# The norm's small matmuls later in each block of keys and values, and a first block that splits x before squaring it

## The chip, the cores and the metric

The kernel runs as one program on the 8 cores of one Trainium2 chip. Each core computes 256 of the 2048 output tokens and loads the keys and values it needs for itself; the cores exchange nothing. The metric is the device time in microseconds (us) of the slowest core. Each core has a matrix engine (TensorE, "PE" in the profile, its weight loads "PEld"), a vector engine (VectorE, "DVE"), ScalarE ("ACT"), GpSimd ("POOL") and SyncE ("SP"), which issues most DMAs. Every engine works through its own list of instructions in order and waits on semaphores for the others.

## What is computed

One layer of a transformer-like block on x of 2048 tokens by 1024 features, all in float32:

```python
def rmsnorm(x, g):
    inv = lax.rsqrt(jnp.mean(xf * xf, axis=-1, keepdims=True) + EPS)
    return (xf * inv * g).astype(x.dtype)

h = rmsnorm(x, pre_attn_g)
proj = h @ w_in                         # q, k, v of 8 windowed heads; q, k, v of 8 "forgetting" heads; gates
out_a = swa_sink_mixer(...)             # sliding window of 128 keys, sinks, relative bias
log_f = jax.nn.log_sigmoid(f_logit + fox_forget_b)
out_b = fox_mixer(...)                  # causal attention over all keys, logits + F[t] - F[s], F = cumsum(log_f)
x = x + rmsnorm(concat(out_a, out_b) @ w_out, post_attn_g)
h = rmsnorm(x, pre_ffn_g)
x = x + rmsnorm(conv_ffn(h, ...), post_ffn_g)
```

## The kernel before

A core goes through stages with a barrier between them: `own_projections` (queries, and windowed keys and values, of its own tokens), `keys_and_values` (keys and values of the forgetting heads for all tokens up to its own, with the windowed attention woven in), `forgetting_attention`, and the output projection and the gated MLP. The change touches `keys_and_values` alone.

Each float32 operand of a large product is split into a high part (a rounded copy, type fp32r, made by ScalarE: `high`, L764) and a low part (the remainder, by VectorE: `low`, L836), and a product takes three passes. The norm's gains go into x with the split; the norm's factor 1/rms, one number for each token, is applied to the results.

The stage works on NB = 8 blocks of BLK = 256 tokens. x of a block comes by one DMA into one buffer `x_raw` (in `all_raw` in the profile), as KD = 8 slices of 128 features. A block has 8 chunks of 4 quarters, so 32 steps; a step of block b is numbered 32 b + its place. In a step TensorE does six matmuls: in the chunks "v0" and "v1" one k of the values (L1027), in "k0" and "k1" two k of the keys (L139 to L141). Each of the four kinds takes two chunks; in all blocks but the last their order is v0, k0, v1, k1. Behind the six matmuls a step may have small side work from the list `STEPS`:

- "N" is the norm's sum (`means`, L1105): the squares, already summed over 8 slices to two by VectorE (`gather`, L843) out of what ScalarE squared (`square`, L770), are summed over the partitions by four float32 matmuls with one moving column each, which the profile counts as eight. VectorE turns the result into the mean (L849), and GpSimd (`rms`) makes the power -1/2 (L682) and a diagonal matrix of it (L686).
- "B" (`broadcast`, L1111) multiplies ones by that diagonal, so that every partition has the factor (`inv_bc`, copied at L854); the keys are scaled with it (L863). The values are scaled by ScalarE with the factor as a column (`values`, L779).
- "R", "T", "C", "S", "O", "D" are the parts of the windowed attention of one head, 30 steps a head (L1050 to L1087 on TensorE, L909 to L952 on VectorE), "X" is a rough product of the forgetting queries with the keys of the block before, whose maximum VectorE keeps (L1119, L961, L965), 16 of them a block at every second step. "F" sums the gates.

All side work with a result in PSUM, "O" and "D" apart, takes one of BANKS = 3 banks in turn, and TensorE may write a bank only when VectorE has read what stood there three turns ago (`bank`, semaphore `side_read`). The turns follow the order of `STEPS`. N and B of block b + 1 are placed in block b (`later`), those of block 0 at a step of their own (`first`). Splits, squares and sums of block b + 1 are made in block b too, at fixed steps: splits at quarter 1 of the chunks in `SPLITS` (steps 5, 9, 13, 17, 21, 25), squares at steps 5 and 9 on ScalarE, the two `gather` at steps 6 and 10 on VectorE. There is one buffer for squares and one for their sums, so a square waits for the `gather` before it, and a `gather` for N of the block before.

SyncE loads x of block b + 1 when all `low` and both squares of block b are done (they were made during block b - 1); queued behind the load of block 1 are the first head's queries and bias (`load_head`), for whose bias GpSimd's `mask(0)` waits, ahead of all its other work in the stage.

Of the kernel before, what the change touches and what calls it, by code (L numbers as in the profile page):

```python
# [26 lines left out]
KD = D // P  # L27
# [463 lines left out]
def keys_and_values(nc, c, dram, R1, win):  # L491
# [6 lines left out]
    N = NB * CHUNKS  # L498
# [17 lines left out]
                STEPS[FIRST_QUARTER + h * HEAD_QUARTERS + quarter].append((kind, h, t))  # L516
    for b in range(NB):
        STEPS[(ends(b, "v1") + 2) * QUARTERS + 1].append(("F", b, 0))
        for kind, first, later in (("N", 5, 12), ("B", 9, 19)):
            STEPS[first if b == 0 else (b - 1) * CHUNKS * QUARTERS + later].append((kind, b, 0))  # L520
        for n, (h, t) in enumerate((h, t) for h in range(H) for t in range(b * TB, (b + 1) * TB)):
            at = (b + 1) * CHUNKS * QUARTERS + 1 + 2 * n if b + 1 < NB else LAST - H + 1 + n
            STEPS[at].append(("X", h, t))
# [7 lines left out]
    with ExitStack() as ctx:  # L531
# [79 lines left out]
        with nc.Block() as block:  # L611
# [144 lines left out]
            @block.scalar  # L756
            def _(act):
                def high(b, k):

                    if b >= 2 and k == 0:  # L760
                        act.wait_ge(k_done, (b - 1) * 2)
                    if k == 0:
                        act.wait_ge(x_in, 16 * (b + 1))
                    nc.scalar.activation(x_hi[:, b % 2, k], x_raw[:, k], ACT.Copy, scale=c["gains"][:, k:k + 1]).then_inc(hi_done, 1)  # L764

                def square(b, e):
                    act.wait_ge(x_in, 16 * (b + 1))
                    if b or e:
                        act.wait_ge(gathered, 2 * b + e)
                    nc.scalar.activation(sq, x_raw[:, e * KD // 2:(e + 1) * KD // 2], ACT.Square).then_inc(squared, 1)  # L770

                def values(n):
                    act.wait_ge(inv_done, n // TB + 1)
                    act.wait_ge(v_done, n + 1)

                    if n >= 2:
                        act.wait_ge(v_out[n % 2], n // 2 * 16)
                        act.wait_ge(z_done, n // 2 * 2)
                    nc.scalar.activation(v_st[:, n % 2].rearrange("p (a b) -> p a b", a=2), ps_v[:, :, 0:VH], ACT.Copy,  # L779
                                         scale=inv[:, n:n + 1]).then_inc(v_copied, 1)  # L780

                def gates(b):

                    act.wait_ge(z_done, b * 2 + 2)
                    nc.scalar.activation(tail[:, b % 2], tail[:, b % 2], ACT.Exp, scale=-1.0).then_inc(tail_done, 1)
                    act.wait_ge(tail_done, b * 2 + 1)
                    nc.scalar.activation(tail[:, b % 2], tail[:, b % 2], ACT.Ln, bias=1.0).then_inc(tail_done, 1)

                def sink(h):

                    act.wait_ge(side_read, TURN["C", h, 0] + 1)
                    if h:
                        act.wait_ge(weighted, h)
                    nc.scalar.activation(sink_e, q_h1[HD:HD + 1, h % 2].bitcast(F32), ACT.Exp, scale=SCALE,
                                         bias=c["heads"][HD:HD + 1, h:h + 1]).then_inc(sink_exp, 1)

                def weights(h, t):
                    act.wait_ge(side_read, TURN["S", h, t] + 1)
                    if h:
                        act.wait_ge(p_lo_done, (h - 1) * WT + t + 1)  # L800
                        act.wait_ge(weighted, h)
                    nc.scalar.activation(prob[:, t], s_sb[:, t], ACT.Exp).then_inc(exp_done, 1)
                    act.wait_ge(exp_done, h * WT + t + 1)
                    nc.scalar.activation(p_hi[:, t], prob[:, t], ACT.Copy).then_inc(p_hi_done, 1)

                for k in range(2):
                    high(0, k)
                for e in range(2):
                    square(0, e)
                for k in range(2, KD):  # L810
                    high(0, k)
                for s in range(LAST):
                    n, quarter = divmod(s, QUARTERS)
                    b, i = divmod(n, CHUNKS)
                    if quarter == 3:
                        for t in range(TB):
                            if n == ends(b, f"v{t}"):
                                values(b * TB + t)
                    if quarter == 2 and n == ends(b, "v1") + 1:
                        gates(b)  # L820
                    for kind, h, t in STEPS[s]:
                        if kind == "C":
                            sink(h)
                        if kind == "S":
                            weights(h, t)
                    if b + 1 < NB and quarter == 1:
                        for k in SPLITS[i]:
                            high(b + 1, k)
                        if i in (1, 2):
                            square(b + 1, i - 1)  # L830

            @block.vector
            def _(dve):
                def low(b, k):
                    dve.wait_ge(hi_done, b * KD + k + 1)
                    nc.vector.scalar_tensor_tensor(x_lo[:, b % 2, k], x_raw[:, k], c["gains"][:, k:k + 1],  # L836
                                                   x_hi[:, b % 2, k].bitcast(F32), ALU.mult, ALU.subtract).then_inc(lo_done, 1)

                def gather(b, e):
                    dve.wait_ge(squared, 2 * b + e + 1)  # L840
                    if b:
                        dve.wait_ge(side, TURN["N", b - 1, 0] + 1)
                    nc.vector.tensor_reduce(sqsum[:, e], sq.rearrange("p k n -> p n k"), AX_X, ALU.add).then_inc(gathered, 1)  # L843
# [124 lines left out]
                DO = {"R": rough, "S": shift, "X": fox_maximum, "D": divide}  # L968
                ONCE = {"T": column, "C": row, "F": forget, "N": rms, "B": broadcast}

                low(0, 0)
                low(0, 1)
                gather(0, 0)
                gather(0, 1)
                for k in range(2, KD):
                    low(0, k)
                dve.wait_ge(const_done, 2)
                for s in range(len(STEPS)):
                    n, quarter = divmod(s, QUARTERS)
# [771 lines left out]
def build_program(shapes):  # L1751
# [5 lines left out]
    with ExitStack() as ctx:  # L1757
        m = Space(nc, ctx, "all")
        c = {
            "ident": m.sb("ident", [P, P]), "below": m.sb("below", [P, P]), "ones": m.sb("ones", [P, P]),  # L1760
            "eye": m.sb("eye", [P, P], F32R), "gains": m.sb("gains", [P, 4 * KD]),
            "heads": m.sb("heads", [P, 2 * H]), "core": m.sb("core", [P, NT + 1]),
            "oT": m.sb("oT", [P, H, Q]),

            "raw": m.sb("raw", [P, max(BLOCK_AT + KD * BLK, OWN_SLOTS * RAW)]),
        }
        c["x_block"] = c["raw"][:, BLOCK_AT:BLOCK_AT + KD * BLK].rearrange("p (k n) -> p k n", k=KD)
        c["weights"] = c["raw"][:, 0:RAWS * UNIT].rearrange("p (r n) -> p r n", r=RAWS)
        c["x_block_in"] = m.sem("x_block_in")
        c["weights_in"] = [m.sem(f"weights_in{i}") for i in range(RAWS)]  # L1770
        R1 = m.sb("parts", [P, 2 * KD * (H * HD + VF)], F32R)

        c["first_parts"] = R1[:, FIRST_PARTS:FIRST_PARTS + 2 * UNIT].rearrange("p (e n) -> p e n", e=2)
        with ExitStack() as attention:
            a = Space(nc, attention, "attention")
            c |= {"causal": a.sb("causal", [P, WT, Q], F32R), "fox_top": a.sb("fox_top", [P, H, Q]),
                  "after": a.sb("after", [P, NT, H]), "total": a.sb("total", [P, NT, H]), "negF": a.sb("negF", [P, NT, H]), "F_ref8": a.sb("F_ref8", [P, H])}
            with ExitStack() as window:
                w = Space(nc, window, "window")
                win = {"k_hh": w.sb("k_hh", [P, KVH, WIN], F32R), "k_l1": w.sb("k_l1", [HD + 1, KVH, WIN], F32R),  # L1780
                       "v_hi": w.sb("v_hi", [P, WT, KVH, P], F32R), "v_lo": w.sb("v_lo", [P, WT, KVH, HD], F32R),
                       "mask": w.sb("mask", [P, WT, Q])}
                own_projections(nc, c, dram, R1, win)
                keys_and_values(nc, c, dram, R1, win)
            forgetting_attention(nc, c, dram, R1)
        output_and_mlp(nc, c, dram, R1)
# [58 lines left out]
```

## Time and profile before

| | us |
|---|---|
| median of 3 runs | 776.22 (775.87 to 776.81) |
| the profiled execution, device time | 774.75 |
| its span on the slowest core (core 6) | 773.1 |
| spans of the eight cores | 759.3 to 773.1 |
| TensorE busy in the span | 647.7 (84%) |
| VectorE busy in the span | 466.4 (60%) |

The times in the rows are of one profiled execution, of core 6 where no other is named, counted from the span's start. Stages of core 6: own projections to about 77 us, keys and values to about 390, forgetting attention to about 520, then output projection and MLP. The granted clock of TensorE is given as a share of its full 2.4 GHz. Row forms are explained where a view first stands.

### The profile page before, as it was taken

The page shows a single profiled execution, that of the slowest core. Times are in us where ns is not written, and L with a number is a line of the kernel's source. Part 1 is how long each engine was busy: PE and PEld are TensorE (multiplying, and loading weights), DVE is VectorE, ACT ScalarE, POOL GpSimd, SP SyncE. Part 2 cuts the span into 40 slices and gives each one's busy share as a digit, 9 for nine tenths or more (in the row PEclk, how much of TensorE's full clock was granted, in tenths as well). Part 3 has the DMA queues.
Part 4 walks back from the last instruction along what each step waited for, and adds up shares of the span by engine and source line. Part 5 has one row for each costly group of instructions (what it writes and reads, how often), then busy time and mean ns, then how long its engine had stood idle before and what let it go on. Part 6 is the DMA issues. An engine that isn't in the chain of part 4 may idle for free. (4 is left out here: it accounts for less than half of the span.)

```text
span 773.1 us, 14987 instructions; the slowest of 8 cores (759.3 to 773.1 us)
## 1 busy us (share of the span) xinstructions
PE 647.7 (84%) x4633; PEld 616.6 (80%) x4633; DVE 466.4 (60%) x859; ACT 313.7 (41%) x559; POOL 110.4 (14%) x155
## 2 busy tenths in 40 slices
PE   3756679889799889899946989979498999999991
PEld 3656679888698889889835878869498999999991
DVE  4775445765567685856721323236578877787855
ACT  4432415131313132221022556566646655555533
POOL 2221132222222213223220000000210000000001
PEclk9887689998989898999956999998799999999996
DMA  8597334151514041311189799617225656666501
GB/s 240 166 230 188 97 89 136 48 127 42 127 37 133 30 141 44 126 43 56 36 173 224 158 220 219 145 43 261 85 82 167 208 178 188 189 186 174 160 2 54
DMA packets 50091, 101.50 MB, mean 131 GB/s; under 512 B 4864, under 2 KB 32384, under 8 KB 47648
## 3 DMA queue, kind: packets, MB, share of 16 engines
q1 hardware_dynamic: 47600, 97.65, 46.1%
q10 hardware_dynamic: 2416, 2.90, 1.7%
q8 instruction: 41, 0.67, 0.4%
q14 instruction: 34, 0.28, 0.1%
HBM read 84.06 MB, written 16.47 MB: 130 GB/s over the span
## 5 line engine op out<-in xcount | busy, mean ns | idle before, releaser
L139 PE MATMUL mlp_units<-mlp_h_hi,all_parts 128*128 128x258 f32 x344 | 99.1, 288 | 9.7 <-POOL mlp_h_lo L1462 9.6
L140 PE MATMUL mlp_units<-mlp_h_lo,all_parts 128*128 128x258 f32 x344 | 98.2, 285 | 0.0
L141 PE MATMUL mlp_units<-mlp_h_hi,all_parts 128*128 128x258 f32 x344 | 97.8, 284 | 0.0
L1027 PE MATMUL kv_v<-all_parts,kv_x_hi 128*128 128x260 f32 x512 | 87.6, 295 | 11.3 <-DVE kv_x_lo L836 10.4
L1572 DVE TENSOR_TENSOR all_parts<-all_raw,all_parts 128x1024 fp32r<-128x1024 f32 x73 | 88.3, 1216 | 5.7 <-ACT all_parts L1488 5.7
L1027 PEld LDWEIGHTS kv_v<-all_parts,kv_x_hi 128*128 128x128 f32 x512 | 73.5, 196 | 12.4 <-issue 11.9
L1244 ACT ACTIVATE fox_prob<-fox_scores,attention_negF 128x258 f32<-128x258 f32 x128 | 60.0, 477 | 50.7 <-PE fox_scores L1337 41.5
L139 PE MATMUL kv_k<-kv_x_hi,all_parts 128*128 128x256 f32 x256 | 79.8, 312 | 0.0
L1351 PE MATMUL fox_o<-fox_prob,fox_value 128*128 128x258 f32 x256 | 79.4, 396 | 0.0
L1488 ACT ACTIVATE all_parts<-all_raw 128x1024 fp32r<-128x1024 f32 x73 | 76.1, 1046 | 4.2 <-PE mlp_units L141 4.2
L141 PE MATMUL kv_k<-kv_x_hi,all_parts 128*128 128x256 f32 x256 | 77.3, 302 | 0.0
L140 PE MATMUL kv_k<-kv_x_lo,all_parts 128*128 128x256 f32 x256 | 77.3, 302 | 0.0
L965 DVE SCALAR_TENSOR_TENSOR attention_fox_top<-kv_steps,kv_negF,attention_fox_top 128x258 f32<-128x258 f32 x120 | 56.5, 480 | 34.3 <-PE kv_steps L1119 31.0
L139 PEld LDWEIGHTS mlp_units<-mlp_h_hi,all_parts 128*128 128x128 f32 x344 | 65.5, 190 | 10.6 <-issue 10.6
L1336 PE MATMUL fox_scores<-fox_q_hl,all_parts 128*128 128x258 f32 x128 | 61.8, 483 | 14.2 <-DMA all_parts<-k_parts 14.2
L141 PEld LDWEIGHTS mlp_units<-mlp_h_hi,all_parts 128*128 128x128 f32 x344 | 66.2, 192 | 0.0
L140 PEld LDWEIGHTS mlp_units<-mlp_h_lo,all_parts 128*128 128x128 f32 x344 | 66.1, 192 | 0.0
L139 PEld LDWEIGHTS kv_k<-kv_x_hi,all_parts 128*128 128x128 f32 x256 | 54.2, 212 | 0.3
L140 PEld LDWEIGHTS kv_k<-kv_x_lo,all_parts 128*128 128x128 f32 x256 | 54.2, 212 | 0.1
L141 PEld LDWEIGHTS kv_k<-kv_x_hi,all_parts 128*128 128x128 f32 x256 | 53.9, 211 | 0.0
L1027 PE MATMUL kv_v<-all_parts,kv_x_lo 128*128 128x260 f32 x256 | 52.8, 289 | 0.0
L139 PE MATMUL own_units<-own_x_hi,own_w_hi 128*128 128x258 f32 (+1 forms) x80 | 28.9, 361 | 27.8 <-DVE own_w_lo L380 12.0
(223 smaller groups left out, 1549.0 us busy)
## 6 DMA issues: line engine op xcount, KB each, us to landing
all_raw<-w_a SPq DMA_DIRECT2D x22, 512.0 KB, 4.6
all_raw<-w_g SPq DMA_DIRECT2D x22, 512.0 KB, 4.7
all_raw<-w_down SPq DMA_DIRECT2D x22, 512.0 KB, 4.5
all_parts<-k_parts SPq DMA_DIRECT2D x21, 512.0 KB, 9.8
all_raw<-xT SPq DMA_DIRECT2D x8, 1024.0 KB, 6.0
all_raw<-w_own SPq DMA_DIRECT2D x10, 512.0 KB, 9.5
v_all<-all_raw SPq DMA_DIRECT2D x16, 260.0 KB, 2.0
k_parts<-kv_k_hi SPq DMA_DIRECT2D x16, 256.0 KB, 2.2
```

The costliest lines, as they stand in the source:

```text
L139: nc.tensor.matmul(out, w_hi, x_hi, start=start, stop=False)
L140: nc.tensor.matmul(out, w_hi, x_lo, start=False, stop=False)
L141: return nc.tensor.matmul(out, w_lo, x_hi, start=False, stop=stop)
L965: nc.vector.scalar_tensor_tensor(out, ps_s[:, turn % BANKS, 0:Q], negF8[:, t, h:h + 1], out, ALU.add, ALU.max).then_inc(side_read, 1)
L1027: i = nc.tensor.matmul(ps_v[:, e, 0:VH], x[:, b % 2, k, t * P:(t + 1) * P], w[:, k, e * VH:(e + 1) * VH], start=first, stop=last)
L1244: nc.scalar.activation(prob[:, u % RING], ps_s[:, u % BANKS, 0:Q], ACT.Exp, scale=SCALE, bias=negF[:, t, h:h + 1]).then_inc(exp_done, 1)
L1336: nc.tensor.matmul(out, k_hh[:, h % 2, keys], q_hl[:, h], start=True, stop=False)
L1351: nc.tensor.matmul(out, value[:, h % 2, t], prob[:, u % RING], start=t == 0, stop=t == NT - 1).then_inc(weighted, 1)
L1488: nc.scalar.activation(w_hi[n % PARTS], raw[:, n % RAWS], ACT.Copy).then_inc(w_hi_done, 1)
L1572: nc.vector.tensor_tensor(w_lo[n % PARTS], raw[:, n % RAWS], w_hi[n % PARTS].bitcast(F32), ALU.subtract).then_inc(w_lo_done, 1)
```

## The change

In every block the norm's sum N for the next block goes from step 12 to step 18, and the broadcast B from step 19 to step 24. For block 0 N goes from step 5 to step 9, and B from step 9 to step 12. TensorE, VectorE and GpSimd all take their order from the same list, so each of them meets these steps later.

At the start of block 0 ScalarE made two splits, both squares, and then six splits; VectorE made two low parts, both sums, and then six low parts. Now all eight splits and low parts come first, then the squares and the sums. No instruction is added or removed.

```diff
-        for kind, first, later in (("N", 5, 12), ("B", 9, 19)):
+        for kind, first, later in (("N", 9, 18), ("B", 12, 24)):
             STEPS[first if b == 0 else (b - 1) * CHUNKS * QUARTERS + later].append((kind, b, 0))
...
-                for k in range(2):
+                for k in range(KD):
                     high(0, k)
                 for e in range(2):
                     square(0, e)
-                for k in range(2, KD):
-                    high(0, k)
...
-                low(0, 0)
-                low(0, 1)
-                gather(0, 0)
-                gather(0, 1)
-                for k in range(2, KD):
+                for k in range(KD):
                     low(0, k)
+                for e in range(2):
+                    gather(0, e)
```

## Rows read from the trace of the kernel before

**Rows 1.** The page, part 1: busy us, share of span, instructions, of each engine.
```profile
PE 647.7 (84%) x4633; PEld 616.6 (80%) x4633; DVE 466.4 (60%) x859; ACT 313.7 (41%) x559; POOL 110.4 (14%) x155
```
**Rows 2.** TensorE's waits, 77 to 392 us: for whom; total, times, longest (us).
```profile
PE kv_steps L1105 <- DVE all_raw L843: 10.7, 5, 2.6
...
PE kv_steps L1050 <- DVE kv_top L909: 6.2, 3, 5.0
...
PE kv_steps L1105 <- DVE kv_top L909: 3.3, 1, 3.3
```
**Rows 3.** Busy time by stretch: each engine's busy us, granted clock, DMA share, GB/s.
```profile
140.60:144.10 3.50, 3.50 (x20) 3.50 (x20) 2.04 (x5) 0.00 (x0) 0.74 (x2) 0.58 0.00 0
144.10:174.70 30.60, 27.35 (x217) 25.73 (x215) 21.14 (x45) 9.65 (x20) 8.03 (x11) 0.99 0.39 107
174.70:181.50 6.80, 5.93 (x29) 5.96 (x30) 2.82 (x7) 0.00 (x0) 1.33 (x2) 0.53 0.00 0
219.00:222.40 3.40, 3.40 (x19) 3.31 (x19) 1.49 (x4) 0.00 (x0) 1.03 (x2) 0.55 0.02 5
253.00:259.80 6.80, 6.28 (x30) 6.31 (x31) 3.21 (x7) 0.00 (x0) 2.85 (x3) 0.52 0.00 0
290.60:297.40 6.80, 6.80 (x33) 6.26 (x34) 3.29 (x5) 1.02 (x2) 3.13 (x3) 0.52 0.00 0
328.20:331.60 3.40, 3.40 (x19) 3.40 (x19) 0.88 (x2) 0.37 (x1) 1.30 (x2) 0.55 0.02 5
```
**Rows 4.** Timeline, block 0's start: start, us, instruction [idle before it, and releaser].
```profile
78.65 0.91 ACT L764 ACTIVATE kv_x_hi<-all_raw,all_gains 128x256 fp32r<-128x256 f32 x2
...
83.62 2.49 ACT L764 ACTIVATE kv_x_hi<-all_raw,all_gains 128x256 fp32r<-128x256 f32 x6
83.81 1.91 DVE L843 TENSOR_REDUCE all_raw<-all_raw 128x256 f32<-128x1024 f32 x1 [1.25 <-ACT all_raw L770]
...
86.27 1.21 PE L1027 MATMUL kv_v<-all_parts,kv_x_hi 128*128 128x260 f32 x4 [3.43 <-DVE kv_x_lo L836]
...
88.23 0.33 SPq L638 DMA_DIRECT2D all_raw<-xT  x1
```
**Rows 5.** Timeline, 93 to 107 us: x of block 1, GpSimd's queue, the first B.
```profile
93.77 0.51 ACT L764 ACTIVATE kv_x_hi<-all_raw,all_gains 128x256 fp32r<-128x256 f32 x1 [7.66 <-DMA all_raw<-xT]
...
97.50 1.82 POOL L691 TENSOR_TENSOR kv_bias<-kv_bias,window_mask 128x774 f32<-128x774 f32 x1 [17.68 <-DMA kv_bias<-bias_copies]
...
100.14 0.61 POOL L686 TENSOR_TENSOR all_raw<-all_ident,kv_inv 128x256 f32<-128x256 f32 x1
...
100.90 1.19 PE L1111 MATMUL kv_steps<-all_raw,all_ones 128*128 128x256 f32 x2 [5.05 <-POOL all_raw L686]
...
105.72 1.08 PE L1105 MATMUL kv_steps<-all_ones,all_raw 128*128 128x1 f32 x8
```
**Rows 6.** Timeline, TensorE: N in blocks 1 to 6.
```profile
138.57 1.02 PE L1105 MATMUL kv_steps<-all_ones,all_raw 128*128 128x1 f32 x8 [3.30 <-DVE kv_top L909]
...
175.57 1.84 PE L1105 MATMUL kv_steps<-all_ones,all_raw 128*128 128x1 f32 x8 [2.49 <-DVE all_raw L843]
...
217.26 1.02 PE L1105 MATMUL kv_steps<-all_ones,all_raw 128*128 128x1 f32 x8 [1.04 <-DVE all_raw L843]
...
253.52 1.84 PE L1105 MATMUL kv_steps<-all_ones,all_raw 128*128 128x1 f32 x8 [2.56 <-DVE all_raw L843]
...
290.04 1.60 PE L1105 MATMUL kv_steps<-all_ones,all_raw 128*128 128x1 f32 x8 [2.47 <-DVE all_raw L843]
...
326.73 1.02 PE L1105 MATMUL kv_steps<-all_ones,all_raw 128*128 128x1 f32 x8 [2.09 <-DVE all_raw L843]
```
**Rows 7.** Timeline, VectorE in block 2: the read behind the reduction.
```profile
175.24 0.42 DVE L909 SCALAR_TENSOR_TENSOR kv_scores_sb<-kv_steps,kv_bias 128x258 f32<-128x258 f32 x1
```
**Rows 8.** Core 7: its N in block 3 (timeline), and the next stretch (by stretch).
```profile
214.37 1.09 PE L1105 MATMUL kv_steps<-all_ones,all_raw 128*128 128x1 f32 x8 [0.34 <-DVE all_raw L843]
...
214.50:218.00 3.50, 3.50 (x31) 3.48 (x32) 1.60 (x6) 0.00 (x0) 1.33 (x2) 1.00 0.02 5
```

## The prediction, made before the change was run

> **What bounds the kernel now.** I read the page first, then the waits of TensorE inside the stage of keys and values, then the granted clock stretch by stretch, then the timeline around each wait. On the page TensorE is busy most of the span and VectorE much less [rows 1]; the change touches only `keys_and_values`, which fills the profile from about 79 to 390 us. In that stage TensorE is the engine that the others wait for, except at a few places [rows 2]. The largest is the norm's own small matmuls (L1105, step "N"): five times they wait for the sum of squares on VectorE (L843), 10.7 us together, and once for a PSUM bank, 3.3 us. Side matmuls (L1050) wait 6.2 us for a bank, most of it one stall of 5.0 in block 3, where x comes late from memory. Two more waits stand in block 0: 3.43 us for `x_lo` and 5.05 us for GpSimd [rows 4, 5]. Each wait on N is followed by a stretch in which the granted clock is 0.52 to 0.58, about the lower of the two levels (1.2 GHz) [rows 3], against 0.99 to 1.00 between them. So an N wait is paid twice.
>
> The stage ends in a barrier between blocks of the program, and the attention stage behind it starts from there, so what this stage gains should arrive at the end whole. All eight cores run the same program; the slowest sets the time. The profiled execution took 774.75 us (span 773.1), the median of the runs is 776.22, so the sum made on the profile gets 1.5 added.
>
> **Part 1: block 0 splits all of x before it squares.** Now ScalarE does two splits, two squares, six splits; VectorE does two subtractions, two reductions, six subtractions. The second square waits for the first reduction, so the six remaining splits start at 83.62 and their subtractions at about 86, and TensorE stands 3.43 us before the third pair [rows 4]. With the splits first, ScalarE makes all eight at 0.415 us each (2.49 for six) from 78.65 to about 82.0; `x_lo` is complete at about 82.6; TensorE needs about 1.24 us for each k at the low clock (six matmuls at 6.80/33 us [rows 3]) and never catches up. The 3.43 us go. The squares come after: square 82.1 to 83.1, reduction to 85.1, square to 86.2, reduction to 88.2. SyncE's load of the next x waits for the last `x_lo` and the second square, now 88.1 and issued at 88.23 [rows 4]; it would be issued at about 86.4, 1.85 us earlier, and the head's q and bias transfers queued behind it likewise.
>
> TensorE then meets the broadcast step "B". Now it runs at step 9 and waits 5.05 us, until 100.90, for GpSimd's diagonal; GpSimd is late because its `mask(0)` waited for the bias transfer until 97.50, then the power and the diagonal follow it [rows 5]. With the queue 1.85 us earlier, GpSimd ends the diagonal 1.85 us earlier and TensorE resumes at 99.05. N at step 9 has to be read by VectorE before the power: N's second reduction is done at 88.2, TensorE reaches N at 90 to 91.5 and spends 1.0 to 1.3 us on it; VectorE reads the mean only behind `gather(1, 0)`, which waits for x: landing now at 93.77 [rows 5], then at 91.9, split 0.5, square 1.04, reduction 1.9, so the mean is read at about 95.5, ahead of the 97.4 at which GpSimd is through with the mask. That cover is 1.9 us; beyond it each us would count. ScalarE's `values(0)` of step 7 waits for the same power and so holds the splits of steps 9 and later; it waits there now too, and is released 1.85 us earlier.
>
> B is at step 12 now, so when TensorE resumes at 99.05 it has the matmuls of steps 10 to 12 behind it. In the profile they lay between the B at 100.90 and the N at 105.72. B takes about 0.6 (its two pieces of 1.19 overlap with what follows), so the point that was reached at 105.72 is reached at 99.67. Block 0 gives 6.0 us (1.85 from the earlier transfer, 4.2 from three steps drawn into the wait). The 3.43 us of the first wait are inside this, not on top: TensorE only arrives earlier at a wait whose end another engine sets.
>
> **Part 2: N from step 12 to 18 of each block.** It runs six times in this form (blocks 1 to 6), with waits of 3.30, 2.49, 1.04, 2.56, 2.47 and 2.09 us [rows 6], 13.95 together. The reduction for which it waits is queued at step 10 on VectorE behind other work; six steps of at least 0.62 us (half of the 1.24 above; some 0.7 with the side matmuls) lie between N's old and new place, about 4 us, longer than any of the reduction's lateness, so N will not wait for it. N's own 1.02 us stay on TensorE (1.84 at the low clock).
>
> What is late next: the three PSUM banks of `kv_steps`. TensorE can go on for two or three side steps, then it needs the bank that VectorE hasn't read, because VectorE is inside that reduction. In block 2 TensorE stops at 173.08 (175.57 less 2.49); without N it goes through steps 13 to 15 (2.1 us) and wants, at 175.2, the bank read at 175.24 to 175.66 [rows 7]: 0.45 us remain. I take 0.5 for blocks 2, 4, 5, and 0.2 for 6 and 0 for 3. In block 1 the wait was for a bank already [rows 6]: TensorE does one step of 0.7 more and still waits some 2.6 of the 3.30.
>
> The clock: half of TensorE's busy time in each low stretch is its price. From [rows 3] that is 5.93/2, 6.28/2, 6.80/2, 3.40/2 and 3.40/2 for blocks 2, 4, 5, 6, 3: 2.97, 3.14, 3.40, 1.70, 1.70, in all 12.9. I take them all back, since a wait of half a us is left where 2 to 2.5 stood. For block 1 (3.50/2 = 1.75) I take nothing, as its wait stays. That N alone does not bring the clock down has one witness: on core 7, block 3's N waited 0.34 us and the next 3.5 us ran at 1.00 [rows 8].
>
> Block by block: 1: 0.7; 2: 2.49 + 2.97 - 0.5 = 5.0; 3: 1.04 + 1.70 = 2.7; 4: 2.56 + 3.14 - 0.5 = 5.2; 5: 2.47 + 3.40 - 0.5 = 5.4; 6: 2.09 + 1.70 - 0.2 = 3.6. Sum 22.6.
>
> **Part 3: B to step 24.** `inv_bc` is needed at step 15 of the next block, `values` need the power at its step 3: both far. B sits six steps behind N instead of seven. GpSimd must have the diagonal by then: 2.97 us from N's start in the good cases (N 1.02, read, power 0.72, diagonal 0.61), against N plus six steps, 5.2 us. Bounds: 0, or with a p_lo of the same step ahead of it in GpSimd's queue (block 6) a fraction of a us. I take 0.
>
> **Part 4: a faster TensorE meets a slower VectorE.** VectorE is busy 21.14 of the 30.60 us between two low stretches [rows 3]; with some 35 instead of 38 us per block it has less room, and every block may show a new short bank wait. The nearest row is the residual 0.45 above; between 0 and about 2 us a block I take 0.5, 3.0 in all.
>
> Sum: 6.0 + 22.6 - 3.0 = 25.6. 774.75 - 25.6 = 749.15, plus 1.5: 750.6, rounded to 750.
>
> **Rivals.**
> A. The clock does not come back: short bank waits plus N's nearly empty matmuls still bring it down once a block. For it: N is 1.02 us of very little work, and block 1 keeps its wait. Against it: core 7 in [rows 8]. It costs the 12.9: 763.5. The Trainium skill, "TensorE: Matmul & The Clock Gate", section "A second HAM failure mode: psum-queue depth-cycling", says that a kernel cycling through PSUM banks idles in small pieces often enough to swing between the two levels; by it this rival would hold. No row here shows swings between the waits.
> B. VectorE's burst at steps 5 to 12 (two reductions of 1.9, four subtractions, the reads) is only met later: each block waits about 2 us for a bank at steps 13 to 17, and with it the clock falls. Then only block 0 and some 1 us per block are left: 12 us, 764. For it: block 1 is just that. Against: block 2's reads are done in time by the rows.
> C. Slower: B becomes a wait for GpSimd's diagonal in every block. GpSimd works in order, with the heads' masks and `p_lo` in its queue, and N's mean is read by a VectorE that lags. If the diagonal is more than 5.2 us behind N (now 3.0 to 3.8), TensorE waits; at the 5.05 of [rows 5] and a low stretch of 3.4 us of price, six times, that is 50 us against 28: about 795. It decides from some 2 us more lag of VectorE or GpSimd at step 18; slower overall needs over 4.5 us of cost per block.
> D. The order in block 0 gives nothing because VectorE's mean behind `gather(1, 0)` becomes late (x landing more than 1.9 us later than reckoned): 1 to 3 us less, inside the range.
>
> **How the numbers follow.** Forecast 0.58 (gain 22 to 33, 743 to 755: all of the sum with neither the 3.0 nor block 1's clock lost is 30.3 to 32), A 0.17, B 0.16, C 0.05, no measurable effect 0.02, more than I see 0.02. The range that leaves out C, the last two and little else is 742 to 765. 0.2% (1.5 us) is about what a measurement can tell from no change. Faster 0.93, same 0.02, slower 0.05.
>
> **What would show it.** N rows with no wait; no low stretch in blocks 2 to 6 other than after the late x of block 3; the 3.43 us wait of the values gone; B of block 0 resuming near 99 after a longer wait, about 6 us; the stage's end some 25 us earlier. A is seen as low stretches behind unwaited Ns, B as waits of L1119 or L1050 on VectorE, C as L1111 waiting for GpSimd. I am wrong about block 0 if GpSimd's mask does not move earlier with the transfer, and about the blocks if the waits that now stand at N return at the banks.

## The result, and the profile after

| | before | changed |
|---|---|---|
| median of the runs shown, us | 775.92 | 753.83 (749.88 to 757.03, 8 runs) |
| profiled execution, device time | 774.75 | 757.03 |
| its slowest core's span | 773.1 (core 6) | 755.3 (core 0) |
| core 6's span | 773.1 | 752.5 |
| TensorE's first work of the attention stage, core 6 | 390.2 | 369.4 |

The ratio is 0.9719, with a 95% interval of 0.9691 to 0.9747: about 22 us. Some executions of any version run several per cent longer, with a lower clock on the cores of one die; all ratios leave them out. The forecast was 750 (a gain of 25.6 from the profile), the range 742 to 765. Core 6 is shown below, as before; it isn't the slowest after, but the same core in both.

TensorE's waits in the stage, changed kernel, core 6 (for whom; total, times, longest). N is L1101 now, B L1107, the windowed attention's first product L1046, X L1115, the subtraction L834, the reduction L841.

```profile
PE kv_v L1023 <- DVE kv_x_lo L834: 10.2, 1, 10.2
PE kv_steps L1046 <- DVE kv_top L907: 9.1, 4, 5.4
PE kv_steps L1107 <- POOL all_raw L686: 7.0, 1, 7.0
PE kv_steps L1115 <- DVE attention_fox_top L963: 1.9, 2, 1.2
```

No row of N (L1101) is left, where 10.7 and 3.3 us stood [rows 2]; the one wait for `x_lo` is the entry into the stage (10.2 us on core 6, 7.0 before; it lies ahead of the first block). Where N stands now, timeline of core 6 (start, us, instruction [idle before it, and releaser]), to be read against [rows 6]:

```profile
141.77 0.95 PE L1101 MATMUL kv_steps<-all_ones,all_raw 128*128 128x1 f32 x8
...
175.34 0.95 PE L1101 MATMUL kv_steps<-all_ones,all_raw 128*128 128x1 f32 x8
...
214.03 1.05 PE L1101 MATMUL kv_steps<-all_ones,all_raw 128*128 128x1 f32 x8
...
248.52 0.95 PE L1101 MATMUL kv_steps<-all_ones,all_raw 128*128 128x1 f32 x8
...
280.56 0.94 PE L1101 MATMUL kv_steps<-all_ones,all_raw 128*128 128x1 f32 x8
...
312.80 0.36 PE L1069 MATMUL kv_steps<-kv_q_hl,window_k_hh 128*128 128x258 f32 x1 [0.51 <-DVE attention_fox_top L963]
313.36 1.02 PE L1101 MATMUL kv_steps<-all_ones,all_raw 128*128 128x1 f32 x8
315.99 0.36 PE L1115 MATMUL kv_steps<-kv_fox_q,kv_k_hi 128*128 128x258 f32 x1 [0.54 <-DVE kv_mean L847]
```

No N waits for longer than 0.1 us, but the last stands between two bank waits; behind the first of them and N the clock fell on six cores of eight in this trace (not on core 6), and on all eight in the trace of e0 below. Now the blocks 2, 4 and 5 by stretch (each engine's busy us, granted clock, DMA share, GB/s), first before, then changed, each from the block's first matmul of the values to the next block's:

```profile
158.30:196.90 38.60, 34.18 (x250) 32.26 (x250) 24.87 (x51) 10.05 (x21) 9.50 (x14) 0.91 0.27 68
...
239.00:275.90 36.90, 34.16 (x252) 32.76 (x252) 25.68 (x51) 9.94 (x21) 8.32 (x12) 0.91 0.23 77
275.90:312.60 36.70, 34.05 (x251) 32.38 (x250) 25.67 (x52) 10.16 (x21) 8.84 (x13) 0.91 0.31 98
```

```profile
154.90:189.30 34.40, 31.94 (x251) 29.92 (x250) 24.12 (x51) 10.08 (x21) 9.82 (x14) 1.00 0.23 69
...
229.90:263.70 33.80, 32.42 (x252) 30.90 (x252) 23.98 (x51) 9.96 (x21) 8.45 (x12) 0.97 0.27 88
263.70:294.90 31.20, 30.95 (x250) 29.55 (x249) 25.20 (x52) 10.20 (x21) 8.80 (x13) 1.00 0.36 118
```

In block 5 TensorE was idle 36.70 - 34.05 = 2.65 us and had a clock of 0.91; it is idle 0.25 us at 1.00 now. VectorE's work is the same, 25 us, now in 31.2.

The same account for all blocks, as a mean over the eight cores. "Idle" is the sum of the gaps between TensorE's matmuls in the block, "low clock" half of TensorE's busy time in the stretches granted at the lower level:

| us | 0 | 1 | 2 | 3 | 4 | 5 | 6 | 7 | stage |
|---|---|---|---|---|---|---|---|---|---|
| before: length | 42.4 | 35.7 | 38.7 | 41.0 | 36.6 | 36.6 | 36.7 | 41.2 | 308.9 |
| idle | 8.3 | 3.3 | 4.4 | 5.9 | 2.8 | 2.7 | 3.6 | 2.4 | 33.4 |
| low clock | 6.3 | 2.1 | 2.8 | 2.9 | 2.8 | 3.2 | 2.1 | 1.0 | 23.1 |
| changed: length | 38.9 | 35.1 | 34.4 | 39.8 | 33.2 | 31.3 | 34.7 | 41.1 | 288.5 |
| idle | 6.5 | 2.6 | 2.5 | 5.4 | 1.4 | 0.2 | 1.4 | 2.4 | 22.5 |
| low clock | 4.7 | 2.0 | 0.0 | 2.3 | 0.2 | 0.0 | 1.6 | 0.7 | 11.5 |
| shorter by | 3.5 | 0.6 | 4.3 | 1.2 | 3.4 | 5.3 | 2.0 | 0.1 | 20.4 |

So 10.9 us of the 20.4 are waits that went and 11.6 are the clock that came back; some 2.1 us return in the rest of TensorE's time; where they lie is not shown. The stages behind it took 380.3 us before and 381.4 after, so nearly all that the stage gained arrived. In this trace the stage also began 2.4 us later than before, in code that the change does not touch, so the spans of the eight cores fell by only 16.9 us on average; in e0 below, the changed kernel again, it began 0.2 later.

Block 0, changed kernel, core 6:

```profile
86.42 0.33 SPq L638 DMA_DIRECT2D all_raw<-xT  x1
...
89.50 0.95 PE L1101 MATMUL kv_steps<-all_ones,all_raw 128*128 128x1 f32 x8
...
92.22 0.51 ACT L764 ACTIVATE kv_x_hi<-all_raw,all_gains 128x256 fp32r<-128x256 f32 x1 [5.89 <-DMA all_raw<-xT]
...
95.65 0.15 DVE L847 TENSOR_SCALAR kv_mean<-kv_steps 128x2 f32<-128x2 f32 x1
96.23 1.82 POOL L691 TENSOR_TENSOR kv_bias<-kv_bias,window_mask 128x774 f32<-128x774 f32 x1 [16.20 <-DMA kv_bias<-bias_copies]
...
99.63 1.19 PE L1107 MATMUL kv_steps<-all_raw,all_ones 128*128 128x256 f32 x2 [6.95 <-POOL all_raw L686]
```

### The profile page after: what moved, and what is told of

Its sections match the earlier page's. It is cut to its first block and busy times, and to the rows that moved or that the text cites. A ratio compares the mean times of both kernels' runs of the same rounds, so it can differ in the third digit from the quotient of the medians.

```text
span 755.3 us, 14987 instructions; the slowest of 8 cores (747.1 to 755.3 us)
## 1 busy us (share of the span) xinstructions
PE 634.1 (84%) x4633; PEld 602.4 (80%) x4633; DVE 465.7 (62%) x859; ACT 314.4 (42%) x559; POOL 110.0 (15%) x155
## 5 line engine op out<-in xcount | busy, mean ns | idle before, releaser
L1240 ACT ACTIVATE fox_prob<-fox_scores,attention_negF 128x258 f32<-128x258 f32 x128 | 60.1, 478 | 49.0 <-PE fox_scores L1333 39.8
L139 PE MATMUL kv_k<-kv_x_hi,all_parts 128*128 128x256 f32 x256 | 77.0, 301 | 0.0
L139 PEld LDWEIGHTS mlp_units<-mlp_h_hi,all_parts 128*128 128x128 f32 x344 | 65.4, 190 | 10.9 <-issue 10.8
L140 PE MATMUL kv_k<-kv_x_lo,all_parts 128*128 128x256 f32 x256 | 73.8, 288 | 0.0
L141 PE MATMUL kv_k<-kv_x_hi,all_parts 128*128 128x256 f32 x256 | 73.7, 288 | 0.0
L834 DVE SCALAR_TENSOR_TENSOR kv_x_lo<-all_raw,all_gains,kv_x_hi 128x256 fp32r<-128x256 f32 x64 | 34.6, 566 | 28.0 <-ACT kv_x_hi L764 27.8
L139 PEld LDWEIGHTS kv_k<-kv_x_hi,all_parts 128*128 128x128 f32 x256 | 50.7, 198 | 0.4
L140 PEld LDWEIGHTS kv_k<-kv_x_lo,all_parts 128*128 128x128 f32 x256 | 50.6, 198 | 0.3
L141 PEld LDWEIGHTS kv_k<-kv_x_hi,all_parts 128*128 128x128 f32 x256 | 50.2, 196 | 0.0
## 6 DMA issues: line engine op xcount, KB each, us to landing
all_raw<-w_own SPq DMA_DIRECT2D x10, 512.0 KB, 10.2
```

The lines of the kernel that those rows point to most:

```text
L139: nc.tensor.matmul(out, w_hi, x_hi, start=start, stop=False)
L140: nc.tensor.matmul(out, w_hi, x_lo, start=False, stop=False)
L141: return nc.tensor.matmul(out, w_lo, x_hi, start=False, stop=stop)
L1240: nc.scalar.activation(prob[:, u % RING], ps_s[:, u % BANKS, 0:Q], ACT.Exp, scale=SCALE, bias=negF[:, t, h:h + 1]).then_inc(exp_done, 1)
```

## The experiments

The first four ran on a chip on which the kernel before took 787.92 us, the next four on one with 775.43, the last four on one with 773.32. So I compare ratios with the kernel before of the same chip, and the stage's lengths (mean of the cores, made as in the table). The stage of the changed kernel was 288.5 and, once more, 287.4 (e0 below), with up to 0.6 us between the two in one block; block 0 took 38.6 to 39.2 in the four runs that have the changed kernel's code there (the change, e0, e4, e8). Smaller differences than these are not readings.

**Which part does it.** `e1_blocks_only`, N and B later in blocks 1 to 7, block 0 as before:

```diff
-        for kind, first, later in (("N", 5, 12), ("B", 9, 19)):
+        for kind, first, later in (("N", 5, 18), ("B", 9, 24)):
```

> Part 2 and 3 alone: N at step 18 and B at step 24 of each block, block 0 as before (splits, squares, N at 5, B at 9). Theory (the two parts add up): blocks 1 to 6 are 16.9 us shorter in the trace of the changed kernel than in that of before (35.0, 34.4, 39.8, 33.2, 31.3, 34.7 against 35.7, 38.7, 41.0, 36.6, 36.6, 36.7), block 0 as before at 42.4, so 17 us under the kernel before, about 759. Rival (block 0 feeds the others, a faster block 0 is what keeps VectorE ahead): less than 12 us.

Measured 0.9759 (0.9734 to 0.9784), the stage 289.9. Blocks 1 to 6 took 34.9, 34.4, 38.7, 33.2, 31.3, 34.4; block 0 41.9. The stage is 19.0 shorter than before, where the theory had 17 and the rival under 12. The later steps alone bring nearly everything; 0.9759 of 775.9 would be 757.

`e2_block0_only`, the changed kernel with the later blocks' N and B back:

```diff
-        for kind, first, later in (("N", 9, 18), ("B", 12, 24)):
+        for kind, first, later in (("N", 9, 12), ("B", 12, 19)):
```

> Block 0's part alone: splits before squares, N at 9, B at 12 in block 0; N at 12 and B at 19 in the later blocks. Theory: the three steps drawn into the wait for B ahead of the diagonal are worth only their price at the high clock (2.1 us), because the low clock that follows the wait lasts as long, whatever work lies under it; with B resuming 1.3 to 1.5 us earlier that makes 3.5 us, about 772.5. Rival (my prediction's working: the steps are worth their price at the low clock): 6.0 us, 770.

Measured 0.9999 (0.9974 to 1.0023): neither. Block 0 came out at 43.3, longer than the 42.4 of before. TensorE's rows tell why (core 1, timeline):

```profile
98.48 1.19 PE L1107 MATMUL kv_steps<-all_raw,all_ones 128*128 128x256 f32 x2 [7.08 <-POOL all_raw L686]
100.34 1.90 DVE L841 TENSOR_REDUCE all_raw<-all_raw 128x256 f32<-128x1024 f32 x1 [0.53 <-ACT all_raw L770]
...
102.38 1.84 PE L1101 MATMUL kv_steps<-all_ones,all_raw 128*128 128x1 f32 x8 [2.71 <-DVE all_raw L841]
```

With B drawn to step 12 the N of block 1, at step 12 too, stands right behind it, and its sum isn't ready: the three steps gained turn into a wait of 2.71. In block 0 the two halves of the change need each other. So this run did not decide what three steps are worth; the rows of the two kernels do, further down.

`e3_split_only`, splits before squares, all N and B at their old steps (5, 12, 9, 19):

> Only the new order of splits and squares in block 0, all N and B at their old steps. Theory: TensorE loses the wait of 3.43 us but now waits some 3 us at N (step 5) for the second sum at 88.2, and then longer at B (step 9), whose end GpSimd sets through the bias transfer; what remains is that transfer's lead of 1.3 to 1.9 us, so 774.5. Rival (the split is the useful part of block 0's change): 3 us or more, 773 or less.

Measured 0.9962 (0.9936 to 0.9987), about 3 us; the stage 305.9, also 3.0 less, but block 0 40.6 against 42.4, so 1.8 us in the block that it touches. B still waits for GpSimd, 6.4 us (core 4) where it was 5.1 (core 6 before), and N waits 1.8 where some 3 were expected. In block 0 that is the theory's size. The whole time and the whole stage have the rival's, with the rest in blocks that the edit leaves alone, so the two are not told apart for certain.

**The wait or N itself.** `e4_wait_at_12` puts the old wait back and leaves N at 18:

```diff
+                    if n < N and b + 1 < NB and b and s % (CHUNKS * QUARTERS) == 12:
+                        pe.wait_ge(gathered, 2 * (b + 1) + 2)
                     for kind, h, t in STEPS[s]:
```

> The changed kernel, but TensorE waits at step 12 of blocks 1 to 6 for the same sum of squares as before and does N's matmuls at step 18 all the same. It separates the wait from the place of N's matmuls. Theory (the wait is what costs, and what brings the clock down): waits of 2.1 to 2.6 us return in blocks 2, 4, 5 and 6, 1 in block 3, and low stretches of 3.4 us or more behind them; 13 to 17 us over the changed kernel, 767 to 771. Rival (the clock fell because wait and N's nearly empty matmuls stood together): the waits return, some 10 us, but low stretches don't; 761 to 764.

Measured 0.9905 (0.9868 to 0.9941), the stage 299.1: 10.6 us over the changed kernel on the stage, some 14 by the ratios, which come from different chips. The waits return in full (core 6, three of them):

```profile
168.36 0.55 PE L139 MATMUL kv_k<-kv_x_hi,all_parts 128*128 128x256 f32 x1 [2.08 <-DVE all_raw L841]
...
243.53 0.41 PE L1053 MATMUL kv_steps<-all_ident,kv_top 128*128 128x128 f32 x2 [3.11 <-DVE all_raw L841]
...
279.66 0.36 PE L139 MATMUL kv_k<-kv_x_hi,all_parts 128*128 128x256 f32 x1 [2.36 <-DVE all_raw L841]
```

Idle time of blocks 2 to 6 is 19.7 us instead of 10.9. The low clock returns in blocks 2 and 4 (2.1 and 2.1 us) but not in 5 and 6 (0.2 and 0.2, against 3.2 and 2.1 before). On core 6, the one shown, the clock of block 2 fell at 165.5, ahead of the wait (166.3 to 168.4) and behind bank waits of 0.61 and 0.92; on the other seven it fell during the wait or behind it. Both expectations are half right: in blocks 5 and 6 a wait of 2.3 to 2.6 us without N behind it brought the clock down on one core of eight.

The trace of the kernel before has the same division. In block 2 the clock fell on all eight cores, and in block 4 on six, while TensorE was still waiting, so N's matmuls had no part in it. In block 5 it fell after N had begun on seven cores (by 0.3 to 1.0 us), in block 6 on all eight (by up to 1.3). Core 6 by stretch, in block 4 ahead of its N (253.52), then in block 5 around the start of its N (290.04) and behind it [rows 6]:

```profile
252.80:253.50 0.70, 0.00 (x0) 0.01 (x1) 0.70 (x2) 0.00 (x0) 0.00 (x0) 0.50 0.00 0
...
290.00:290.30 0.30, 0.26 (x3) 0.29 (x3) 0.18 (x1) 0.00 (x0) 0.00 (x0) 1.00 0.00 0
290.35:291.60 1.25, 1.25 (x8) 1.25 (x7) 0.00 (x0) 0.00 (x0) 0.00 (x0) 0.50 0.00 0
```

`e5_n_three_times` turns it round, no wait and much N (with `e0_changed`, the changed kernel itself, on the same chip):

```diff
-                    for t in range(TB):
+                    for t in list(range(TB)) * 3:
                         for e in range(2):
                             i = nc.tensor.matmul(out[:, t:t + 1], sqsum[:, e, t * P:(t + 1) * P], ...)
```

> The changed kernel itself, beside the three others on the same chip, as the common reference. Its ratio to the kernel before was 0.972; the stage of keys and values 288.5 us on the mean of the cores, against 308.9.

Measured 0.9715 (0.9682 to 0.9747), the stage 287.4.

> The changed kernel, with N's four small matmuls done three times over (the result is the same), so about 2.9 us of nearly empty TensorE work instead of 0.95 at step 18, with no wait. Rival A of the prediction (N's empty work alone brings the clock down once it is long enough): low stretches behind N in blocks 1 to 6, 2 to 3.4 us each on top of the 1.9 of work: 22 to 30 us over the changed kernel. Theory (only waits bring it down, matmuls of whatever width hold it up): 6 or 7 times 1.9, 12 to 13 us over the changed kernel, with no new low stretches.

Measured 0.9990 (0.9971 to 1.0010), the stage 306.4, 19.0 over e0. My theory there is refuted, and rival A's mechanism is shown for an N of this length, though not its 22 to 30 us: the low clock cost 21.4 us where it cost 10.4, with 1.1 to 1.7 us in each of blocks 2, 4 and 5, where there had been none. It fell there on seven, five and five cores of eight. Core 7, block 4, timeline and then by stretch:

```profile
260.20 2.74 PE L1101 MATMUL kv_steps<-all_ones,all_raw 128*128 128x1 f32 x24
```

```profile
260.40:263.80 3.40, 3.40 (x31) 3.40 (x31) 1.39 (x3) 0.62 (x2) 1.72 (x2) 0.98 0.33 115
263.80:267.20 3.40, 3.40 (x18) 3.40 (x18) 0.53 (x2) 0.00 (x0) 0.88 (x2) 0.52 0.12 41
```

TensorE is busy throughout, its last wait (0.69 us) ended 3 us before N, and still the clock falls behind those 2.74 us. So N's own work, three times as long, can stand for a wait.

**How much is too much.** `e6_n_at_14` (`("N", 9, 14)` in place of `("N", 9, 18)`):

> The changed kernel with N of the later blocks at step 14 instead of 18, two steps behind its old place. TensorE should arrive some 1.4 us later than it did before, so waits of about 1 us are left in blocks 2, 4, 5 and less in 6 and 3. Theory (wait and N's nearly empty 0.95 us count together for the clock, as the run with N three times over suggests): about 2 us of both together bring it down again, 1.7 us a block in blocks 2, 4, 5, so with the waits 6 to 8 us over the changed kernel. Rival (waits of 1 us are too short to bring it down): 2 us over it.

Measured 0.9771 (0.9735 to 0.9807), the stage 289.8, 2.4 over e0. N waited 1.25, 1.36, 0.95 and 0.74 us in blocks 2, 4, 5 and 6 on core 4. The low clock cost 1.1, 0.9, 0.9 and 0.0 us on the mean of the cores. In blocks 4 and 5 it fell behind N, on four cores of eight. In block 2 it is not N's: it fell on five cores right behind the bank waits of 0.61 and 0.92 us, ahead of N, which then waited for nothing; on the three cores where N waited, it did not fall. The changed kernel has those bank waits too, and its clock fell there on no core. Block 6 was 2.5 us shorter than in e0 (32.2 against 34.7), so the 2.4 is made of 4.9 us lost in the blocks before it and these 2.5 gained. By size this is nearer to the rival, by the falls in blocks 4 and 5 it is half the theory. In block 4 N had the same wait and the same length on cores 5 and 4 (timeline, then the next stretch):

```profile
242.62 1.02 PE L1101 MATMUL kv_steps<-all_ones,all_raw 128*128 128x1 f32 x8 [1.36 <-DVE attention_fox_top L963]
...
244.00:248.00 4.00, 4.00 (x34) 3.72 (x34) 3.29 (x6) 1.02 (x2) 2.96 (x4) 1.00 0.00 0
```

```profile
244.28 1.02 PE L1101 MATMUL kv_steps<-all_ones,all_raw 128*128 128x1 f32 x8 [1.36 <-DVE attention_fox_top L963]
...
246.50:249.80 3.30, 3.30 (x17) 2.76 (x17) 2.10 (x5) 1.02 (x2) 2.38 (x3) 0.50 0.00 0
```

The same wait and the same work were followed by a fall on one core and not on its neighbour.

`e12_n_at_20` (`(("N", 9, 20), ("B", 12, 26))`):

> The changed kernel with N at step 20 and B at 26. In block 6 N at step 18 stands between two bank waits of 0.51 and 0.54 us, and a low stretch follows on seven cores of eight. Theory (the three together bring the clock down there): N two steps on is clear of the scores' waits, the low stretch of block 6 goes, 1.7 us under the changed kernel, the rest unchanged. Rival (block 6's low stretch comes from the bank waits alone, or N meets new ones): no difference.

Measured 0.9702 (0.9662 to 0.9742), no difference by the ratio; on the stage 285.1, 2.3 under e0. Block 6's low clock went from 1.6 to 0.0, gone on all eight cores, and the block from 34.7 to 33.3, as the theory had it. (The expectation's seven cores of eight are six in the one trace of the changed kernel and eight in the other.) N meets a new wait of 0.92 us there (for the scores' read), and block 2's idle time rises from 2.5 to 3.5. "The rest unchanged" failed: block 3 became 2.1 us shorter (37.2 against 39.2), more than block 6; no run shows why. The place 18 was good, not the best for block 6.

**Block 0's next late thing.** `e7_head_first`:

```diff
+                load_head(0)
                 sp.wait_ge(lo_done, KD)
                 sp.wait_ge(squared, 2)
                 sp.dma_start(x_raw, dram["xT"][1]).then_inc(x_in, 16)
-                load_head(0)
```

> The changed kernel, with the first head's queries and bias loaded at the start of the stage, ahead of SyncE's wait for x's buffer. It tests whether GpSimd's mask, held by the bias transfer, still sets the end of block 0's wait. Theory: the mask is done before 88, and the next thing late is the mean, which VectorE reads behind gather(1, 0) at about 95.7; the diagonal is ready at about 97.2 instead of 99.5, so 2.3 us under the changed kernel. Rival (the transfer was the only thing late): B waits no more, 5 to 6 us under it.

Measured 0.9726 (0.9699 to 0.9752), the stage 286.2, block 0 38.0 against 38.7: 0.7 us. The ratio shows no gain over e0's 0.9715, and unchanged code gave 38.6 to 39.2 in block 0, so a gain is barely shown; the rows show why it is small. GpSimd's mask is done at 87.9 and no longer in the way; it then waits 11.38 us for the mean, which VectorE reads at 98.97 behind the sum of block 1 (core 4):

```profile
86.03 1.85 POOL L691 TENSOR_TENSOR kv_bias<-kv_bias,window_mask 128x774 f32<-128x774 f32 x1 [4.43 <-DMA kv_bias<-bias_copies]
...
95.54 0.51 ACT L764 ACTIVATE kv_x_hi<-all_raw,all_gains 128x256 fp32r<-128x256 f32 x1 [7.63 <-DMA all_raw<-xT]
...
98.97 0.15 DVE L847 TENSOR_SCALAR kv_mean<-kv_steps 128x2 f32<-128x2 f32 x1
99.26 0.72 POOL L682 TENSOR_TENSOR kv_inv<-kv_mean,kv_minus_half 128x2 f32<-128x2 f32 x1 [11.38 <-DVE kv_mean L847]
```

The theory's mechanism, with at most a third of its size. `e10_head_first_n6` is this with `("N", 6, 18)`:

> As the run before, and block 0's N at step 6 instead of 9, so that VectorE reads the mean ahead of gather(1, 0). Theory (the order on VectorE is what is late next): TensorE waits some 2 us at N for the second sum (done at about 88.4), the diagonal is ready at about 91, and TensorE passes B at step 12 (about 94) without waiting; 4 to 6 us under the changed kernel, and no low stretch at 95 to 105. Rival (x of block 1 is late next, and its splits, squares and sums then hold TensorE at steps 12 to 18): half of that or less.

Measured 0.9668 (0.9633 to 0.9702), the stage 283.8, 3.6 under e0, all of it in block 0 (35.0). The theory had 4 to 6 us, a B that waits no more and no low stretch at 95 to 105. The last held on all eight cores. B still waits: 3.5 us on core 3, 0 to 2.5 on the others, and a bank wait of 1.1 to 1.4 follows. On core 3 the mean is now ahead of the sum, but behind the low part of step 5, which waits for x:

```profile
93.44 0.48 DVE L834 SCALAR_TENSOR_TENSOR kv_x_lo<-all_raw,all_gains,kv_x_hi 128x256 fp32r<-128x256 f32 x1 [6.66 <-ACT kv_x_hi L764]
93.84 0.15 DVE L847 TENSOR_SCALAR kv_mean<-kv_steps 128x2 f32<-128x2 f32 x1
```

**Block 3's late x.** `e8_x_first`:

```diff
-                    if i == 0:
-                        if more and b:
-                            sp.wait_ge(lo_done, (b + 1) * KD)
-                            sp.wait_ge(squared, (b + 1) * 2)
-                            sp.dma_start(x_raw, dram["xT"][b + 1]).then_inc(x_in, 16)
+                    if i == CHUNKS - 1 and b + 2 < NB:
+                        sp.wait_ge(lo_done, (b + 2) * KD)
+                        sp.wait_ge(squared, (b + 2) * 2)
+                        sp.dma_start(x_raw, dram["xT"][b + 2]).then_inc(x_in, 16)
```

> The changed kernel with each block's load of x issued by SyncE one chunk earlier in its list, ahead of the next head's queries and bias, so that in block 2 it no longer queues behind a wait for that head and its seven transfers. Theory (the 4.7 to 5.4 us that TensorE waits in block 3, and the low stretch behind, come from x issued late): block 3 is 5 to 6.5 us shorter (about 33.5 instead of 39.2). Rival (VectorE's burst at that place, not x, holds the bank): under 2 us.

Measured 0.9698 (0.9669 to 0.9728), the stage 283.9, 3.5 under e0, block 3 35.6 against 39.2. The rows show SyncE's order for the x that block 3 splits (that of block 4) in e0 and in e8 (core 4 of both):

```profile
188.02 1.09 SPq L619 DMA_DIRECT2D kv_q_hl<-q_parts  x2
189.16 0.59 SPq L619 DMA_DIRECT2D kv_q_h<-q_parts  x1
189.79 2.00 SPq L624 DMA_DIRECT2D kv_bias<-bias_copies  x4
191.94 0.36 SPq L653 DMA_DIRECT2D all_raw<-xT  x1
```

```profile
183.18 0.34 SPq L652 DMA_DIRECT2D all_raw<-xT  x1
183.88 1.09 SPq L619 DMA_DIRECT2D kv_q_hl<-q_parts  x2
```

e8's stage began 2.1 us earlier on this core, so x is issued 6.7 us earlier. x was late because it was issued late. On this core 1.56 of 4.91 us of the bank wait stay, ended by VectorE's read (L906 there), so the gain is 3.6 and not 5 to 6.5.

`e11_all_three` puts e8 and e10 together:

> x's loads first as in the run before, the first head's loads at the stage's start, and block 0's N at step 6. Theory (the two are in different blocks and add up): 3.6 us from block 0, as measured in the stage, and 5 to 6.5 from block 3, so 9 to 10 us under the changed kernel and a ratio to the kernel before of about 0.96. Rival (x's earlier loads collide with the head's and bias transfers, and other blocks get longer): no better than the earlier run with N at 6 (0.967).

Measured 744.92 us, 0.9638 (0.9610 to 0.9666), the stage 280.9, 6.5 under e0: 3.5 from block 0 and 3.3 from block 3. The two add up, at about the sizes that they had alone (3.6 and 3.5), not to the 9 to 10 expected. This version beats the kernel before and the changed one.

## Why the prediction was right, and where it was off

**The direction, the place and the two payments: right.** N's wait went in every block, the clock came back in blocks 2, 4 and 5 as reckoned (8.8 us before, 0.2 after, against 9.5 in the sum), e1 and the table put most of the gain in the blocks where the sum had it, and the gain came through the barrier but for 1.1 us.

**Block 0: the step that failed.** I counted 6.0 us; the trace has 3.5. The misjudged term is "4.2 from three steps drawn into the wait": I priced steps 10 to 12 at what they took in the profile, right behind the wait, at the low clock. But the low clock belongs to the wait, not to those steps. It lasts until 106.0 before and 105.4 after, and in the changed kernel steps 13 to 15 lie under it. By stretch, the kernel before and then the changed one, core 6:

```profile
101.50:106.60 5.10, 5.10 (x28) 5.01 (x26) 3.10 (x4) 2.27 (x5) 0.00 (x0) 0.56 0.14 52
```

```profile
100.20:105.10 4.90, 4.90 (x23) 4.81 (x22) 4.27 (x8) 2.31 (x5) 0.00 (x0) 0.50 0.15 54
105.10:107.00 1.90, 1.90 (x16) 1.90 (x16) 1.73 (x5) 0.00 (x0) 0.00 (x0) 0.91 0.00 0
```

At the point that the sum named, behind step 12, it was nearly right: TensorE was there at 105.72 before and at 100.26 after, 5.5 us earlier. But steps 13 to 15 then took it to 105.11 at the low clock, twice their price, and 2.4 us were lost again. Three steps are worth their price at the high clock, 3 x 0.7 = 2.1 us (2.2 from the end of N to B's wait in the changed kernel). With B resuming at 99.63 instead of 100.90 (1.3, and 0.2 for the later entry into the stage) that makes 3.6; measured are 3.5 on the mean and 3.2 on core 6. This is read from the rows of the two kernels; no run isolates it, since e2, made for it, came out at nothing. The other term, 1.85 for the earlier transfer, came out at 1.27 (97.50 to 96.23), though x was issued 1.81 earlier. The mean was read at 95.65, reckoned 95.5. That VectorE's order behind x is the next late thing, 1.9 us away, was written down as cover; e7 and e10 show it holding once the bias is out of the way.

**Blocks 1 to 6: 22.6 less 3.0 forecast, 16.8 measured.** The waits: 6.7 forecast (13.95 less the residuals 2.6 and 1.7 and the 3.0), 9.2 measured as idle time, of which some 2.2 came back in the rest. The bank waits in block 2 (0.54) and block 4 (0.69) stand where 0.5 was put; block 5 has none, and block 4 has a second one, 0.52 at B. The clock is the term that was too large: 12.9 forecast, 9.8 measured. It stayed in block 3, where x is late and where I had taken 1.70 back (2.9 before, 2.3 after); with x issued earlier, in e8, it is 0.6. And it stayed in block 6, where I had priced the residual wait at 0.2: there are two of 0.5 with N between, and e12 shows that moving N from between them is enough. So the step behind the 12.9 that failed is "I take them all back": in blocks 3 and 6 only 0.6 and 0.5 of 1.7 each came.

**Rival A, in part.** It claimed that short bank waits plus N's nearly empty matmuls bring the clock down. It did not hold in blocks 2, 4 and 5, where it was to cost most. But its mechanism is real: in e5 2.7 us of N do it with no wait, and in block 6 the fall on six cores came behind a wait of 0.5 and 1.0 of N, and on three of them before a second wait of 0.5 had ended. Short bank waits by themselves can do it too, as block 2 of e6 shows on five cores. The one witness that I had against it, core 7 in [rows 8], had a wait of 0.34 and 1.09 of N before it; it spoke for N behind one short wait, and I let it speak for N between waits. The Trainium skill, "TensorE: Matmul & The Clock Gate", section "A second HAM failure mode: psum-queue depth-cycling", tells of a kernel that cycles through PSUM banks and whose TensorE idles in small pieces often enough for the clock to swing between the two levels. Block 6 agrees in part: there are waits of about 0.5 us on every core and a fall on six (not on core 6, where they are 0.51 and 0.54). But N's own work is a part of it: in e12, with N moved, no core's clock fell there.

**Rivals B and C.** B (the burst is only met later) holds for block 1, as the sum said: 2.60 us of its 3.30 stand, at L1046. The clock of block 1 stays low too (2.1 us before, 2.0 after). C did not occur: B waits for GpSimd in block 0 alone, on all eight cores; in the later blocks six steps behind N were room enough. (Its sum, 50 us against 28, comes to about 798, not 795.) No run put B nearer to N than six steps, so where C would begin wasn't tried.

## What to carry to other kernels

A wait of the matrix engine is paid twice when the granted clock falls with it, so a wait of 2 us in each round of a loop is worth moving a small product by some steps; it only has to come later than the burst on the engine that feeds it. When a step is drawn under a wait, count it at the high clock: the low stretch stays behind the wait and covers whatever comes next. And in an in-order queue look for what stands behind the transfer that you have just hidden: here the mask, then the mean, then x, one after the other.

## What the runs showed of the hardware that I had not expected

A fall of the clock without a wait: 2.74 us of N's matmuls, with TensorE busy all the time, were followed by 3.4 us at 0.52 (e5, core 7), and a wait of 1.36 us with 1.02 of them by a fall on four cores and by none on the other four (e6). In block 5 a wait of 2.3 to 2.4 us alone brought the clock down on one core of eight (e4), while the wait of 2.5 with N behind it did so on all eight in the kernel before, on seven of them only after N had begun. And bank waits of 0.61 and 0.92 us within 3 us were followed by a fall on five cores of eight (e6, block 2), in the changed kernel, where they stand too, on none.
